# Fewer and moved TensorE warm-up matmuls at three places, and outer products issued ahead of the first-layer products, in a two-block transformer kernel

### What does this kernel compute?

```python
def hybrid_layer(...):                       # first block
    proj = einsum(rmsnorm(x, norm_mix_g), w_in)
    ...
    o_a = chunk_causal_attention(q_a, k_a, v_a, (MLA_NOPE + MLA_ROPE) ** -0.5)
    ...
    # the index scores pick the top_k = 128 keys that o_b attends to
    o_b = indexed_sparse_attention(q_b, k_b, v_b, q_i, k_i, w_i * (IDX_HEADS ** -0.5), top_k)
    ...
    return x + hierarchical_moe(rmsnorm(x, norm_ffn_g), ...)
x = rmsnorm(x, final_norm_g)

def second_block(...):
    h = rms_norm(x, g_mix[l])
    proj = h @ w_in[l]
    ...
    x = x + merged @ w_out[l]
    h2 = rms_norm(x, g_ffn[l])
    # queries against 128 subkeys per half, 8 heads, top 16: a gate for each
    # (token, expert) of 128 * 128 experts, gelu(h2 @ u) * gate, times v
    x = x + peer_ffn(h2, w_peer_q[l], peer_subkeys[l], peer_u[l], peer_v[l])
```

### What was edited?

At the first place the warm-ups go from fifteen to eight. At the second, ten warm-ups at the start of the stage become four, which wait for the first squared row tile of the second norm. At the third, six warm-ups ahead of the transposes and five behind them are dropped, with the wait between. In the same stage the outer product of a step is issued ahead of that step's first-layer products.

```diff
                         e.wait_ge(*i_sum(24))
-                        warm(e, 15, 7)
+                        warm(e, 8, 7)
...
                         def _(e):
-                            warm(e, 10, 7)
+                            e.wait_ge(*n_sq(4 * norm.use + 1))
+                            warm(e, 4, 7)
                             norm.pe_turn(e)
...
                     def _(e):
-                        warm(e, 6, 7)
                         norm.pe_turn(e)
-                        e.wait_ge(*n_keptV(12 + 4))
-                        warm(e, 5, 0)
                         e.wait_ge(*n_keptV(12 + 8))
                         for step in range(NQ + NM):
-                            for q in firsts(step):
-                                pe_first(e, q, bank[place(q)], last_at(q))
                             o = outer(step - NQ)
                             if o is not None:
                                 pe_outer(e, o)
+                            for q in firsts(step):
+                                pe_first(e, q, bank[place(q)], last_at(q))
```

### What did one profiled run look like?

The page is one execution under the profiler, slowest core; times in us unless marked ns, Lnnn a source line. Parts: engine busy times, 40 slices in busy tenths (PEclk is TensorE's granted clock), DMA queues, the critical chain, the costliest instruction groups (busy, mean ns, idle before and its releaser), DMA issues. The chain is left out here.

```text
span 3244.2 us, 35202 instructions
## 1 busy us (share of the span) xinstructions
PE 3006.0 (93%) x13329; PEld 2327.5 (72%) x13329; DVE 1967.0 (61%) x3221; ACT 1270.1 (39%) x2073; POOL 403.7 (12%) x293
## 2 busy tenths in 40 slices
PE   7888999889999699889889899999999996999998
PEld 3445666667788445665656578899999995888887
DVE  2155332368788415543442338889888885888886
ACT  2123432247677312442422223335666552333232
POOL 0000000011000000000000000011111442444442
PEclk9997799889999899988789999999999998999999
DMA  3111024247677310121012222367777999999996
GB/s 152 47 34 45 1 79 142 99 183 285 257 281 275 146 58 33 53 78 47 1 44 94 88 81 109 115 221 247 267 262 268 353 338 328 374 380 379 380 380 230
DMA packets 159926, 586.93 MB, mean 181 GB/s; under 512 B 15248, under 2 KB 87568, under 8 KB 131472
## 3 DMA queue, kind: packets, MB, share of 16 engines
q1 hardware_dynamic: 99856, 421.07, 35.5%
q0 software_dynamic: 41472, 138.45, 11.5%
q10 hardware_dynamic: 18432, 25.17, 2.1%
HBM read 556.29 MB, written 66.09 MB: 192 GB/s over the span
## 5 line engine op out<-in xcount | busy, mean ns | idle before, releaser
L2012 POOL DMA_INDIRECT RG<-in_un,EI x128 | 175.7, 1372 | 1439.5 <-DVE EI L2190 1054.9
L2467 PE MATMUL bank<-VH,GL 128*128 128x512 f32 x768 | 299.9, 391 | 31.2 <-DVE VR0r L2456 30.4
L2469 PE MATMUL bank<-VH,GH 128*128 128x512 f32 x768 | 299.6, 390 | 0.0
L2012 POOL DMA_INDIRECT RG<-in_vn,EI x128 | 185.3, 1448 | 305.6 <-DVE X L2026 282.3
L2026 DVE SCALAR_TENSOR_TENSOR X<-RG,DG,X 128x1024 f32<-128x1024 f32 x128 | 164.0, 1281 | 45.5 <-DMA RG<-in_vn,EI 42.0
L2467 PEld LDWEIGHTS bank<-VH,GL 128*128 128x128 f32 x768 | 144.8, 189 | 62.0 <-issue 31.8
L2023 DVE CUSTOM_DVE_ANT_0 RG<-RG,HR 128x1024 f32<-128x1024 f32 x128 | 156.4, 1222 | 32.2 <-DMA RG<-in_un,EI 31.6
L1996 PE MATMUL bank<-HTl,UH0r 128*128 128x384 f32 x512 | 173.1, 338 | 0.0
L1997 PE MATMUL bank<-HTh,UH0r 128*128 128x384 f32 x512 | 172.9, 338 | 0.0
L643 PE MATMUL bank<-W,HT 128*128 128x512 f32 (+2 forms) x384 | 155.1, 558 | 19.1 <-ACT SU L712 14.4
L1996 PE MATMUL bank<-HTl,UH1r 128*128 128x384 f32 x512 | 172.6, 337 | 0.0
(11 more groups left out here) (547 smaller groups left out, 7416.3 us busy)
## 6 DMA issues: line engine op xcount, KB each, us to landing
UR<-in_u SPq DMA_DIRECT2D x64, 1024.0 KB
VR<-in_vn SPq DMA_DIRECT2D x32, 2048.0 KB, 9.2
UP<-in_wup SPq DMA_DIRECT2D x22, 2048.0 KB, 8.0
DN<-in_wdn SPq DMA_DIRECT2D x32, 1024.0 KB, 7.6
W<-in_weights SPq DMA_DIRECT2D x20, 1536.0 KB, 6.9
W<-in_weights SPq DMA_DIRECT2D x14, 2048.0 KB, 8.3
aspill<-GA ACTq DMA_DIRECT2D x128, 192.0 KB
wspill<-VR SPq DMA_DIRECT2D x12, 2048.0 KB, 9.6
```

The lines of the kernel that those rows point to most:

```text
L2012: e.indirect_dma_start(RG[q % RR], None, d["un" if what == "u" else "vn"][:, :], off).then_inc(*row_in[q % RR].up(16))
L2467: e.matmul(bk, r(gl[:, a, t]), r(vh[:, a, :]), start=g == 0 and a == 0, stop=False)
L2469: i = e.matmul(bk, r(gh[:, a, t]), r(vh[:, a, :]), start=False, stop=g == 31 and a == 3)
```

### How long did it take before?

| what | before |
|---|---|
| median of three runs | 3234.18 us |
| the profiled execution, its own time | 3245.98 us |
| its span | 3244.2 us |
| mean granted clock of TensorE | 0.946 |
| TensorE matmul busy | 3006.0 us (93%) |
| VectorE busy | 1967.0 us (61%) |
| ScalarE busy | 1270.1 us (39%) |
| warm-up matmuls (L291), recorded | 120, median 592 ns, from 274.5 to 1927.0 us |

### What happened to the run time?

Change in run time: +1.1%.

| what | before | after |
|---|---|---|
| median, four runs each | 3236.02 us | 3276.94 us |
| span of the profiled execution | 3244.2 us | 3274.9 us |
| mean granted clock of TensorE | 0.946 | 0.941 |
| TensorE's matmuls busy | 3006.0 us | 2989.7 us |

The kernel became slower by 1.07%: the ratio is 1.0107, 95% interval 1.0069 to 1.0146. The forecast was 3243 us within 3215 to 3272 us, from the 3234.18 us that was then known of the kernel before. The measured median is 5 us above that range; the same 1.07% on the base of the forecast is 3268.8 us, within it.

The account below looks back on a forecast made before the run. TensorE waits for other engines at the three warm-up places and itself sets the pace past 1929 us. 3234 + 1 - 1 + 2 + 10 gave about 3246 us, lowered to 3243 us because some waits let other engines catch up; range 3215 to 3272 us.

Parts of the forecast that it names:

- The swap takes slack from the outer products: Expert layer: the swap takes one first-layer product, about 4 us of TensorE, from the slack of every outer product.
- Its price, 10 us: Expert layer: waits of TensorE, guessed at five or six in 96 outer products, delay the stage: +10 us.
- One place had been read: Outer product at 2304.3 us: its successor's operand is finished by ScalarE only at 2306.2 us, a 1.9 us wait.
- The first place, 0 us for the shorter warm-up: Ahead of first attention: VectorE's selection sets the start, so seven fewer warm-ups end 6 us earlier and free nothing: 0 us.
- the 1 us that was set down for it: First attention: idle time grows to 7 us, so it may start at half clock: +1 us.
- The attention stays at half clock until about 365 us, as before: First attention: clock stays at half until about 365 us, 67 matmuls in 20 us against 120 at full clock.
- its way to the other side: First attention regains full clock some 45 us earlier, worth about 20 us: 3214 us; chance of faster 0.22.
- The second place, -1 us: Transposes released at 1114.9 us: warm-ups placed just ahead may give them full clock: -1 us.
- The third place, +2 us: Expert layer's first product, 1929.1 us: without warm-ups it starts at half clock, 2 us lost of its first 4.

### Why the forecast had the right sign and too small a size

The kernel took 1.07% more time (3276.94 us against 3236.02 us, interval 0.69% to 1.46%), some 41 us where 9 us were forecast; by more runs of both kernels it is 0.72%, 24 us. The main cause is the swap in the expert layer. With the swap alone, all warm-ups kept, the kernel took 0.84% more (interval 0.45% to 1.22%); with the fewer and moved warm-ups alone it took 0.22% less (interval 0.47% less to 0.04% more), which is no difference that can be told. The stretch from the expert layer's first product to the last stage's first product went from 780.2 to 819.4 us with the whole change and to 813.3 us with the swap alone. TensorE's waits for ScalarE's scaled one-hot tiles in it went from 5.7 to 38.8 us and 35.3 us. Each of these stretches and waits is from one profiled execution; with the warm-ups alone the stretch was 785.8 us.

**The swap takes slack from the outer products: right. Its price, 10 us: wrong by more than three times.** This is the step that failed. One place had been read, where a tile was ready 1.9 us too late for the new order because VectorE made it late, and five or six such waits were guessed in 96 outer products. With the swap alone the stretch grew by 33.1 us, with fourteen waits. At the very outer product that had been read there was none: the one ahead of it waited 1.9 us, for the first reason below. With that wait gone (the old order in the steps behind those without a first-layer product) the forecast one came, 1.81 us. That the waits of the new order had the size of the one that was read was luck. Two things were missed.

- The waits have a pattern that stands in the program. The pace of first-layer products leaves twelve steps without any. In the new order two outer products stand in a row there, and the second needs tiles that ScalarE scales only behind the GELU of the product just ended and a copy: 0.49 and 0.60 us of work, the gaps between, and 1.26 us for the scaling, against 1.05 us of TensorE's own. The first nine such places made TensorE wait 1.42 to 2.15 us each, 16.6 us in all, and behind three of them its clock fell for a while (a mean of 0.62 from 2424 to 2428 us, 0.57 from 2464 to 2468 us and from 2505 to 2509 us). With the old order put back in the steps behind the empty ones alone, 24.8 of the 39.2 us came back.
- The late waits are long. After 2580 us VectorE waits for gathered rows ahead of its one-hot tiles; with less slack this reaches TensorE. Behind such waits of 2.85 and 3.15 us TensorE waited 5.05 and 7.24 us, and the five late waits were 22.1 us in all; three of them stand at the last three of the twelve places. Behind them TensorE runs at half clock, 1.2 GHz: the outer product after the wait of 5.05 us took 2.07 us, not 1.05 us. Part of the 39.2 us is this. In its table of states the Trainium skill (TensorE: Matmul & The Clock Gate, Part 1: The HAM clock gate) puts the clock at 2.4 GHz when TensorE is busy and at 1.2 GHz when it has been idle; the trace agrees, with 1.00 before the wait and 0.50 after it.

**The first place, 0 us for the shorter warm-up: right.** With eight warm-ups in place of fifteen attention began at 288.4 us, before at 288.8 us: VectorE's selection sets it. TensorE had idled 7.19 us and attention began at half clock, as forecast; the 25th score matmul of L427 started at 299.3 us, before at 298.2 us, which is the 1 us that was set down for it.

**The attention stays at half clock until about 365 us, as before: not something that the program fixes.** In six profiled executions the clock came back at 366 and 381 us with fifteen warm-ups, and at 328 us three times and 427 us once with eight. The last score matmul of L427 started at 409.2 and 415.9 us, and at 391.9, 392.2, 392.6 and 438.8 us. A stage whose end moves by 47 us from one execution to the next can't be charged to the change, and the 17.3 us gained there in the profiled pair is not a gain of it. The forecast named this as its way to the other side, worth about 20 us. It did come in the profiled execution, and the kernel was slower all the same. The same section of the Trainium skill's page calls the number of matmuls that run at the lower clock before the rise "run-variable"; these runs agree that it varies. The page gives 500 ns either way for the rise under sustained matmuls; here the rise came 99 us apart (328 to 427 us), and the measurement decides. Whether fewer warm-ups make the early return likelier (three of four against none of two) stays open; it was not tried with enough executions.

**The second place, -1 us: right in direction.** From the first square of the second norm to the first projection it took 14.54 us before (1108.29 to 1122.83 us) and 12.89 us after (1096.28 to 1109.17 us): -1.6 us. The granted clock around the transposes was 0.95 in place of 0.66.

**The third place, +2 us: right.** From the first product to the first outer product the expert layer took 292.1 us before, 292.2 us with the swap alone, 293.7 us with the warm-ups alone, and 294.9 us with the whole change: +1.6 and +2.8 us.

**A repair that looked plain did harm.** With ScalarE scaling its tiles ahead of the GELU, the kernel took 2.44% more time than before (interval 1.96% to 2.92%): ScalarE waited 213.6 us for VectorE (43.5 us in the changed kernel) and held up the GELUs and weight splits behind it.

### What carries over to other kernels?

Before an issue order is changed, count for every producer how much work of the consumer lies between its release and its use, in the worst step and not in the usual one: steps in which the spacer work is absent are to be found in the schedule itself, and their number times the missing slack is a first estimate of the price (here twelve times 1.85 us, 22 us, where the stage lost 39.2 us). Then look for the places where the producer is itself held up: there the waits were 2.5 to 7.2 us long. A stage whose clock comes back at a different time in each execution wants several profiles before its length is credited to a change.

### What did the runs show of the hardware?

The same code regained TensorE's full clock at 366 us in one execution and at 381 us in another; with eight warm-ups ahead of it, at 328 us three times and at 427 us once. TensorE was busy by the profile on both sides of the rise: in the window from 330 to 365 us it was so for 35.00 of 35 us, at a granted clock of 0.50 with 109 matmuls in the kernel before and at 1.00 with 209 in the kernel after. So the busy time of a profile does not show at which clock a stage ran. After a wait of 5.05 us TensorE was at half clock (0.50), and so it was for a while behind three of nine waits of 1.42 to 2.15 us.
